# Powers of the state table on GpSimd, the second table moved up, and the last norm in pairs of tiles

**Trace summary.** The page is one execution under the profiler, slowest core; times in us unless marked ns, Lnnn a source line. Parts: engine busy times, 40 slices in busy tenths (PEclk is TensorE's granted clock), DMA queues, the critical chain, the costliest instruction groups (busy, mean ns, idle before and its releaser), DMA issues.

```text
span 2689.0 us, 38085 instructions
## 1 busy us (share of the span) xinstructions
PE 2626.8 (98%) x15914; PEld 2217.4 (82%) x15914; DVE 1473.8 (55%) x2218; ACT 1050.5 (39%) x1496; POOL 104.9 (4%) x118
## 2 busy tenths in 40 slices
PE   6999999999999999999999999999999999999997
PEld 3689888888898888888888888988889987988887
DVE  8868555565563333465555555834336676834335
ACT  4534222233242222365555554522224655522223
POOL 5610000000000000000000000000000000000000
PEclk8999999999999999999999999999999999999999
DMA  6074555422322222222222222232221122232220
GB/s 242 2 287 166 200 199 190 180 71 94 110 96 102 106 103 87 86 83 73 81 72 71 71 71 95 72 117 102 93 95 48 64 85 73 85 119 95 94 94 32
DMA packets 46246, 282.89 MB, mean 105 GB/s; under 512 B 6129, under 2 KB 8561, under 8 KB 20098
## 3 DMA queue, kind: packets, MB, share of 16 engines
q1 hardware_dynamic: 40146, 238.02, 25.3%
q0 software_dynamic: 5936, 42.51, 4.3%
HBM read 278.41 MB, written 2.10 MB: 104 GB/s over the span
## 4 chain that ended last, share of the span: by engine, by line
PE 84%; DVE 10%; ACT 3%; DMA 2%; issue 1%; POOL 0%; DVEq 0%; SPq 0%; ACTq 0%
PE PS L653 17%; PE PS L655 17%; PE PS L654 17%; PE PS L788 4%; PE PS L790 4%; PE PS L789 4%; PE PS L877 1%; PE PS L625 1%; PE PS L817 1%; PE PS L818 1%; PE PS L819 1%; PE PS L745 1%; PE PS L746 1%; PE PS L744 1%; DMA adab<-adaw 1%
## 5 line engine op out<-in xcount | busy, mean ns | idle before, releaser
L653 PE MATMUL PS<-Hl,Wh 128*128 128x512 f32 x1256 | 489.0, 389 | 0.8 <-DVE Wl L1563 0.7
L654 PE MATMUL PS<-Hh,Wl 128*128 128x512 f32 x1256 | 488.6, 389 | 0.0
L655 PE MATMUL PS<-Hh,Wh 128*128 128x512 f32 x1256 | 488.6, 389 | 0.0
L1140 ACT CAST Wh<-raw 128x2048 fp32r<-128x2048 f32 (+2 forms) x156 | 281.3, 1847 | 403.3 <-PE PS L655 380.7
L1563 DVE TENSOR_TENSOR Wl<-raw,Wh 128x2048 fp32r<-128x2048 f32 (+2 forms) x160 | 347.2, 2208 | 66.4 <-ACT Wh L1140 66.2
L653 PE MATMUL PS<-Gl,Wh 128*128 128x512 f32 x880 | 342.4, 389 | 0.0
L655 PE MATMUL PS<-Gh,Wh 128*128 128x512 f32 x880 | 342.3, 389 | 0.0
L654 PE MATMUL PS<-Gh,Wl 128*128 128x512 f32 x880 | 342.3, 389 | 0.0
L653 PEld LDWEIGHTS PS<-Hl,Wh 128*128 128x128 f32 x1256 | 235.7, 188 | 50.2 <-DVE Wl L1563 1.4
L655 PEld LDWEIGHTS PS<-Hh,Wh 128*128 128x128 f32 x1256 | 235.7, 188 | 49.0
L654 PEld LDWEIGHTS PS<-Hh,Wl 128*128 128x128 f32 x1256 | 235.8, 188 | 48.8
(11 more groups left out here) (435 smaller groups left out, 4785.1 us busy)
## 6 DMA issues: line engine op xcount, KB each, us to landing
raw<-wstream SPq DMA_DIRECT2D x152, 1024.0 KB, 5.9
raw<-wstream SPq DMA_DIRECT2D x64, 768.0 KB, 4.4
adab<-adaw POOLq DMA_DIRECT2D x40, 1024.0 KB, 5.6
raw<-wstream SPq DMA_DIRECT2D x20, 512.0 KB, 3.4
raw<-adap SPq DMA_DIRECT2D x4, 1024.0 KB, 10.6
ada_land<-adap SPq DMA_DIRECT2D x4, 1024.0 KB, 18.9
X<-xT SPq DMA_DIRECT2D x1, 2048.0 KB, 7.9
XU<-xU SPq DMA_DIRECT2D x1, 1536.0 KB, 15.5
```

What stands on the lines that cost most here:

```text
L653: mm(o, Wh[:, s, c0:c0 + P], xl[:, k, :], start=k == 0, stop=False)
L654: mm(o, Wl[:, s, c0:c0 + P], xh[:, k, :], start=False, stop=False)
L655: last = mm(o, Wh[:, s, c0:c0 + P], xh[:, k, :], start=False, stop=k == kt - 1)
L1140: nc.scalar.copy(w_high(p, h, widths[h]), raw[:, h, 0:widths[h]]).then_inc(split_h, 1)
```

**Starting point.**

- median of 3 runs: 2692.43 us (2692.06 to 2692.64)
- profiled execution, own time: 2690.77 us
- its span: 2689.0 us
- mean granted TensorE clock: 0.993
- busy: PE / DVE / ACT / POOL: 98% / 55% / 39% / 4%
- chain that ended last: PE / DVE / ACT / DMA: 84% / 10% / 3% / 2%

**Reference program.**

```python
def s5_mixer(h, a_re, a_im, log_step, b_re, b_im, c_re, c_im, d, w_out):
    lr = jnp.minimum(a_re.astype(f32), -1e-4)
    li = a_im.astype(f32)
    dt = jnp.exp(log_step.astype(f32))[:, None]
    mag = jnp.exp(lr * dt)
    abr = mag * jnp.cos(li * dt)
    abi = mag * jnp.sin(li * dt)
    den = lr * lr + li * li
    qr = ((abr - 1.0) * lr + abi * li) / den
    qi = (abi * lr - (abr - 1.0) * li) / den
    br, bim = b_re.astype(f32), b_im.astype(f32)
    bbar_re = qr[..., None] * br - qi[..., None] * bim
    bbar_im = qr[..., None] * bim + qi[..., None] * br
    ...

def layer_norm(x, g, b):
    xf = x.astype(F32)
    mu = jnp.mean(xf, axis=-1, keepdims=True)
    var = jnp.mean(jnp.square(xf - mu), axis=-1, keepdims=True)
    return ((xf - mu) * lax.rsqrt(var + LN_EPS) * g.astype(F32) + b.astype(F32)).astype(x.dtype)
```

**Modification.** The powers AP_ and QP move from VectorE to GpSimd, which starts them when VectorE has the first power. VectorE doubles the rotations meanwhile (k = 0 to 3, and half of k = 4), waits for the powers before the first table, and makes the second table `s5_f1(1)` and the first scaled input `s5_uu(0)` before the column work, where `s5_f1(1)` stood behind `s5_states(0)`. In the last norm VectorE works on two tiles in one operation and leaves the gain to ScalarE, which applies gain and bias in one activation. In the second half TensorE forms minus the mean in one product, and for tiles 4 to 7 the differences X - mean in PSUM by two products each (`centred`); ScalarE squares the mean; tiles 6 and 7 are finished on VectorE.

```diff
@@ tensor, end
-            norm_sums(8, 1)
+            b, c = norm_bank(8, 1), half(1)
+            pe.wait_ge(nm_xs, 2 * LN_INDEX[8] + 2)
+            mm(PS[:, b + 1, c], ones_d, nv[:, 0, c], start=True, stop=True).then_inc(nm_mean, 1)
+            pe.wait_ge(nm_sa, square_adds_done(8, 6, 1))
+            mm(PS[:, b, c], ones_d, SQA[:, c], start=True, stop=False)
+            pe.wait_ge(nm_sq, squares_done(8, 7, 1))
+            mm(PS[:, b, c], ones_d, sq[:, 1, c], start=False, stop=True).then_inc(nm_mm, 1)
+            pe.wait_ge(free_dve, N_PAIRS - 1)
+            for i in range(2):
+                mm(centred(i), ones_d, twice(nv[:, 0, c]), start=True, stop=False)
+                mm(centred(i), ident, X[:, 4 + 2 * i:6 + 2 * i, c], start=False, stop=True).then_inc(nm_ctr, 1)
@@ scalar, norm
+                    if n == 8:
+                        if h and k >= 4:
+                            t = centred(0)[:, k - 4, :]
+                        A(X[:, k, c], t, ACT.Identity, bias=shift(k), scale=LNP[:, 6, k:k + 1]).then_inc(nm_l, 1)
+                        continue
...
                     normed(n, 0, (6, 7), shift)
+                    if n == 8:
+                        act.wait_ge(nm_mean, 2 * LN_INDEX[8] + 2)
+                        A(mu[:, half(1)], PS[:, norm_bank(8, 1) + 1, half(1)], ACT.Square).then_inc(nm_m2, 1)
                     rsqrt_estimate(n, 1)
...
-                normed(n, 1, range(KT), shift)
+                normed(n, 1, range(KT - 2 if n == 8 else KT), shift)
@@ vector, opening
-            step(TS(pr[16], ar[:, 1, :], -1.0, None, ALU.add))
-            square(1)
...
-            products4(ar[:, 1:8, :], ai[:, 1:8, :], rep(QP[:, 0, 0, :], 7), rep(QP[:, 1, 0, :], 7), 7)
-            sums2(QP[:, 0, 1:8, :], QP[:, 1, 1:8, :], 7)
-            dve.sem_inc(s5_s["tab"], 1)
+            TS(pr[16], ar[:, 1, :], -1.0, None, ALU.add).then_inc(s5_s["rot1"], 1)
...
+            for k in range(4):
+                double(k, 0, 32)
             dve.wait_ge(nm_mm, 8)
             TS(PS[:, 7, :], PS[:, 7, :], RMS_EPS, None, ALU.add).then_inc(nm_v, 1)
-            for k in range(4):
-                double(k, 0, 32)
+            double(4, 0, 16)
...
             dve.wait_ge(bc_in, 16)
+            dve.wait_ge(s5_s["tab"], 1)
             s5_f1(0)
-            double(4, 0, 32)
+            double(4, 16, 32)
+            double(5, 0, 16)
             dve.wait_ge(s5_s["ru"], 1)
-            step(V_.tensor_copy(PS[:, 0, 448:], PS[:, 5, 0:NC_S5]))
-            double(5, 0, 16)
+            link(V_.tensor_copy(PS[:, 0, 448:], PS[:, 5, 0:NC_S5]))
+            dve.wait_ge(xu_in, 16)
+            s5_uu(0)
+            s5_f1(1)
...
-            dve.wait_ge(xu_in, 16)
-            s5_uu(0)
             dve.wait_ge(s5_s["sel"], 1)
...
             s5_states(0)
-            s5_f1(1)
@@ vector, last norm
+                    if n == 8:
+                        for k in (0, 2):
+                            step(TT(tmp[:, k:k + 2, c], X[:, k:k + 2, c], twice(mu[:, c]), ALU.subtract))
...
+            def last_pair(k):
+                c = half(0)
+                t = tmp[:, k % 4:k % 4 + 2, c]
+                if k >= 4:
+                    dve.wait_ge(nm_l, normed_done(8, k - 3, 0))
+                    link(TT(t, X[:, k:k + 2, c], twice(mu[:, c]), ALU.subtract))
+                TT(t, t, twice(Rn[:, c]), ALU.mult).then_inc(nm_t, 2)
+
+            def last_half():
+                b, c = norm_bank(8, 1), half(1)
+                dve.wait_ge(nm_mm, 8 + halves_done(8, 1))
+                dve.wait_ge(nm_m2, 1)
+                STT(nv[:, 2, c], PS[:, b, c], LN_EPS, mu[:, c], ALU.add, ALU.subtract).then_inc(nm_v, 1)
+                for k in (0, 2):
+                    step(TT(tmp[:, k:k + 2, c], X[:, k:k + 2, c], twice(PS[:, b + 1, c]), ALU.add))
+                dve.wait_ge(nm_r0, 1 + halves_done(8, 1))
+                newton(Rn[:, c], nv[:, 2, c], mu[:, c], nv[:, 1, c])
+                for k in (0, 2):
+                    TT(tmp[:, k:k + 2, c], tmp[:, k:k + 2, c], twice(Rn[:, c]), ALU.mult).then_inc(nm_t, 2)
+                for i in range(2):
+                    dve.wait_ge(nm_ctr, i + 1)
+                    ins = TT(centred(i), centred(i), twice(Rn[:, c]), ALU.mult)
+                    if i == 0:
+                        ins.then_inc(nm_t, 2)
+                    else:
+                        link(ins)
+                for k in (6, 7):
+                    TS(X[:, k, c], centred(1)[:, k - 6, :], LNP[:, 6, k:k + 1], LNP[:, 7, k:k + 1], ALU.mult, ALU.add).then_inc(nm_y, 1)
@@ vector, last_down
+                            if n == 8 and h == 1 and x == KT - 2:
+                                link(ins)
+                                STT(nv[:, 0, c], nv[:, 0, c], -1.0, X[:, KT - 1, c], ALU.mult, ALU.subtract).then_inc(nm_xs, 1)
@@ gpsimd
+            pool.wait_ge(s5_s["rot1"], 1)
+            square(1)
+            step(TTg(pr[18], pr[16], lr, ALU.mult))
+            step(TTg(pr[19], ai[:, 1, :], li, ALU.mult))
+            step(TTg(pr[20], ai[:, 1, :], lr, ALU.mult))
+            step(TTg(pr[21], pr[16], li, ALU.mult))
+            squared(1)
+            step(TTg(pr[18], pr[18], pr[19], ALU.add))
+            step(TTg(pr[20], pr[20], pr[21], ALU.subtract))
+            square(2)
+            step(TTg(QP[:, 0, 0, :], pr[18], pr[17], ALU.mult))
+            step(TTg(QP[:, 1, 0, :], pr[20], pr[17], ALU.mult))
+            squared(2)
+            square(4)
+            squared(4)
+            products4(ar[:, 1:8, :], ai[:, 1:8, :], rep(QP[:, 0, 0, :], 7), rep(QP[:, 1, 0, :], 7), 7)
+            sums2(QP[:, 0, 1:8, :], QP[:, 1, 1:8, :], 7)
+            pool.sem_inc(s5_s["tab"], 1)
...
-            pool.wait_ge(s5_s["tab"], 1)
             pool.wait_ge(bc_in, 16)
             s5_f(0)
```

More of the change, by code:

```diff
@@ L305, in build @@
         nm_xb = sem("nm_xb")
+        nm_m2, nm_ctr, nm_y = sem("nm_m2"), sem("nm_ctr"), sem("nm_y")
         acc_half = sem("acc_half")
@@ L325, in build @@
             "fir", "mods", "cact", "ab", "sel", "rn", "ru", "abu", "tab", "e", "f", "tr", "ftc", "kx", "kf", "inc",
-            "xin", "inter", "yi", "y", "gh", "gl", "xr", "us", "xu", "u", "f1", "row", "col", "rnp", "bb", "nc", "prm_a", "prm_v")}
+            "xin", "inter", "yi", "y", "gh", "gl", "xr", "us", "xu", "u", "f1", "row", "col", "rnp", "bb", "nc", "prm_a", "prm_v", "rot1")}
         lb_diff, lb_done = sem("lb_diff"), sem("lb_done")
@@ L431, in half_tile, with twice, centred @@
             return PS[:, 4 * (p % 2) + 2 * h + i // 2, (i % 2) * H2:(i % 2) * H2 + H2]
+        def twice(a):
+            return a.rearrange("p (o n) -> p o n", o=1).broadcast_to([P, 2, H2])
+        def centred(i):
+            return PS[:, 4 * (N_PAIRS % 2) + 2 + i, :].rearrange("p (m n) -> p m n", m=2)
         HID = {"A": 0, "CV": 22, "B": 30, "C": 52, "D": 84}
@@ L498, in _ @@
             for k in range(0, KT, 2):
-                sp.wait_ge(nm_l, normed_done(8, k + 1, 1))
+                if k < 6:
+                    sp.wait_ge(nm_l, normed_done(8, k + 1, 1))
+                else:
+                    sp.wait_ge(nm_y, 2)
                 sp.dma_start(out[:, k:k + 2, half(1)], X[:, k:k + 2, half(1)]).then_inc(out_done, 16)
@@ L1167, in normed @@
                     t = tmp[:, k % 4, c]
-                    if n < 8:
-                        A(Hh[:, k, c], t, ACT.Identity, bias=shift(k)).then_inc(nm_h, 1)
+                    if n == 8:
[3 more added lines that the diff above has]
+                        continue
+                    A(Hh[:, k, c], t, ACT.Identity, bias=shift(k)).then_inc(nm_h, 1)
                     if n in LN_INDEX:
-                        A(X[:, k, c], t, ACT.Identity, bias=shift(k)).then_inc(nm_xb if n < 8 else nm_l, 1)
+                        A(X[:, k, c], t, ACT.Identity, bias=shift(k)).then_inc(nm_xb, 1)
             def norm(n, shift=None):
@@ L1932, in rstd @@
                     STT(nv[:, 2, c], PS[:, b, c], eps, nv[:, 0, c], ALU.add, ALU.add).then_inc(nm_v, 1)
-                    for k in range(AHEAD):
-                        step(TT(tmp[:, k % 4, c], X[:, k, c], mu[:, c], ALU.subtract))
+                    if n == 8:
+                        for k in (0, 2):
+                            step(TT(tmp[:, k:k + 2, c], X[:, k:k + 2, c], twice(mu[:, c]), ALU.subtract))
+                    else:
+                        for k in range(AHEAD):
+                            step(TT(tmp[:, k % 4, c], X[:, k, c], mu[:, c], ALU.subtract))
                 else:
@@ L1951, in scaled @@
                     if k >= AHEAD:
-                        if n == 8 and k >= 4:
-                            dve.wait_ge(nm_l, normed_done(8, k - 4, h))
                         link(TT(t, X[:, k, c], mu[:, c], ALU.subtract))
@@ L1959, in scaled @@
                     STT(t, X[:, k, c], gain(k), Rn[:, c], ALU.mult, ALU.mult).then_inc(nm_t, 1)
+            def last_pair(k):
[21 more added lines that the diff above has]
+                        ins.then_inc(nm_t, 2)
```

(40 more changed lines are left out.)

**Estimate beforehand.** TensorE was taken to bound the kernel (98% busy), but to stand idle at the two ends changed. Savings of 3.2 + 1.7 + 1.2 = 6.1 us, less a little for sharing, gave 2686.8 us, range 2684.6 to 2690.0.

**Effect.** Run time stayed within half a per cent, down by 0.16%.

| | before | after |
|---|---|---|
| median | 2693.65 us (20 runs) | 2689.16 us (20 runs) |
| ratio | | 0.9984, interval 0.9978 to 0.9991 |
| profiled execution, span | 2689.0 us | 2685.7 us |
| mean granted TensorE clock | 0.993 | 0.994 |

One execution of each kernel took far longer than the others (5311 and 3619 us), and the ratio is taken from the others. The ratio is 4.3 us less (0.0016 x 2693.65), with an interval of 2.4 to 5.9 us. The two profiled spans differ by 3.3 us.

The account below looks back on a forecast made before the run.

Parts of the forecast that it names:

- the case without the clock's part: Whole kernel if the first products of states do not gain the 1.7 us from keeping 2.4 GHz: 2688.0 us.
- sharing: VectorE and GpSimd working side by side: a little taken off the 6.1 us sum of savings.
- The wait for the second table: Opening, behind the state scan: with the table done early the products start near 52.8 us, 3.2 us less.
- The clock: Opening, first 32 products of states: a gap of about 1.9 us keeps 2.4 GHz, 1.7 us more saved, chance 55%.
- The powers on GpSimd: Opening, beside the path: the powers take 12 us on GpSimd against 6.4 on VectorE, table ready near 26 to 27 us.
- The slack behind the first table: Opening, behind the table that waits for GpSimd's powers: 1.5 us of slack.
- The last norm: End: estimate about 1 us later, reciprocal to last tile 6.1 to about 3.5 us, stores cost 0.3: 1.2 us saved.
- That all of the opening's gain reaches the end: Both ends, where TensorE stands idle: what is taken off those chains comes off the whole time almost unchanged.

Follow-up runs that it names:

- the opening alone: The kernel before with the change's opening (powers on GpSimd, second table early) and the last norm as before: 2689.11 us, ratio 0.9985 (0.9976 to 0.9994).

**Why the prediction was right in its sum and wrong in one term.**

The forecast was 2686.8 us in a range of 2684.6 to 2690.0, that is 5.6 us less than the 2692.43 us known then; measured were 2689.16 us and a ratio of 0.9984, 4.3 us less. The chances were 0.50 for faster by over 0.2% and 0.46 for within 0.2%; the measured 0.16% is the second, and its interval (0.09 to 0.22%) just reaches the first. The time given for the case without the clock's part, 2688.0 us, leaves out the 0.5 us that the sum took off for sharing; by the same sum it would be 2688.5.

The main cause of the measured gain is the place of the second table (VectorE's part of Ft for the second tile, `s5_f1(1)`): it no longer stands between the first state scan and TensorE's first products of states. With that one line moved and all else as before the kernel took 0.9983 of the time before (0.9974 to 0.9992); with the change's opening but that line put back it took 1.0004 (0.9995 to 1.0013).

**The wait for the second table (forecast 3.2 us): right.** Before, the first products came 14.40 us after the first scaled input on VectorE, after the change 11.17: 3.23 us less.

**The clock (55% for 1.7 us): right.** The forecast was that the products keep 2.4 GHz when TensorE's gap shrinks from 4.6 us to about 2; it shrank to 1.5. The granted clock was 1.00 through the shorter gap instead of a mean of 0.75, and the 32 products took 1.96 us instead of 3.57. With the old gap left in place and filled with useless matmuls they took 1.89 us, though they then started 0.4 us later than before: it is TensorE's idleness that had cost it. The page "TensorE: Matmul & The Clock Gate" of the Trainium skill, section "What's actually happening", says that the throttled state is the default and activity lifts it; the filled gap agrees.

**The powers on GpSimd (12 us, ready at 26 to 27 us, beside the path): right.** They took 11.66 us against 6.22 on VectorE and ended at 26.31. The "GPSIMD Engine Reference" of the Trainium skill, section "Engine selection", puts two-input elementwise work at about twice VectorE's time; here it is 1.9 times. The move's use is to make room. With the powers left on VectorE and the table early, the column work (VectorE's short operations that make ABg for TensorE) came so late that the first scaled input slipped by 2.1 us, and the trace was ahead of the kernel before by 2.8 us at the second products, where the opening with the powers moved was ahead by 4.7. The timing can't separate these two (0.9983 and 0.9985), so this share rests on one trace each.

**The slack behind the first table (forecast 1.5 us): nearly used up.** The column work ended 1.4 us later than before and 0.56 us ahead of TensorE's need. The forecast took off about 0.5 us in all for sharing between VectorE and GpSimd. The early table's two products took 1.28 and 1.75 us instead of 0.7 each beside a busy GpSimd, 1.6 us more, and only the slack kept that off the path. With the powers on GpSimd but the table late, on the path, the same sharing made the table 1.6 us longer and the trace 1 us longer at the second products.

**The last norm (forecast 1.2 us): the step that failed.** The forecast was 1 us more ahead of the reciprocal, 6.1 us of tiles becoming 3.5, and 0.3 us more in the stores. Measured were 1.41 more, 6.11 becoming 3.80, and 0.73 more: 0.17 us saved. Each piece had the right sign and each missed on the same side, by 0.4, 0.3 and 0.4 us. In the first piece VectorE waited 1.50 us for the square of the mean, which stood behind two tiles in ScalarE's queue. The tiles were counted by VectorE's operations, but ScalarE ends last: its last six activations take 0.50 to 0.52 us each, not the 0.43 of three in a row before (1.31 us). The last four stores are issued within 2.80 us instead of 5.04, and the last one ends 3.42 us after its tile instead of 2.69. With the new norm alone the kernel took 1.0001 of the time before (0.9991 to 1.0010). With the square put ahead of the two tiles and nothing else changed, the stretch from the last addition to the end fell from 16.34 to 15.26 us, so that order was 1.1 us of the first piece; the kernel took 0.9977 (0.9967 to 0.9987), which the timing can't tell from the whole change's 0.9984.

**That all of the opening's gain reaches the end: neither shown nor refuted.** The trace after is ahead by 4.4 us at the second products and by 3.1 at the last addition to X; the opening alone goes from 4.7 to 3.1. But the stretch between these two points varies more than that, though almost all of it is code that no kernel here changes: 2603.7 us in the trace before, the shortest of the eight, and 2605.4, 2607.3 and 2607.3 in the three others with the table late; 2605.0, 2605.3, 2605.3 and 2609.0 in the four with it early. So the 1.3 to 1.6 us lost need no cause other than a short stretch in the one trace of the kernel before. The medians (4.3 and 4.0 us less) lie closer to the opening's gain in the traces.

**What to carry to other kernels.**

Look for work that stands between the end of a serial chain and the engine that waits for it but doesn't depend on that chain, and move that first: one line, without the big move to a slower engine, gave a gain (4.6 us) that the timing can't tell from the whole change's (4.3). Price TensorE's idle gaps twice, once as the wait and once as the time at 1.2 GHz behind it. When an engine gets a small new step on a critical chain, put it ahead of the independent tiles in its queue: here that order alone was worth 1.1 us in the trace. And look at which engine ends last: fewer operations on VectorE didn't shorten ScalarE's.

**What the runs showed of the hardware that was not expected.**

Two VectorE products of 128x512 whose inputs both lie in SBUF took 1.28 and 1.75 us beside a busy GpSimd, and 0.70 and 0.69 us where GpSimd stood still; GpSimd's own operations rose from 1.27 to 1.60 and from 1.06 to 1.39 us. The starts fit taking turns: VectorE's first product, begun at 36.14, ends 0.55 us after GpSimd's operation (36.87), and its second ends 0.54 us after the next one (38.55). The doublings of the rotation table, with one input in PSUM, kept their time beside GpSimd (0.69 and 0.68 us for 512 elements). "SBUF — State Buffer" of the Trainium skill, section "Who interferes with whom", says this: a VectorE instruction with two SBUF inputs contends with a GpSimd instruction that reads SBUF, and one with a single SBUF input, outside the two-port modes, doesn't. Its section "SBUF: two separate sides" adds that whichever of the two starts first has the shared port pair for its whole length. The trace agrees with both.

The kernel before already had one such meeting: the second product of its first table took 1.54 us (28.58) beside GpSimd. So where such a pair meets matters: early, it made the second table 1.6 us longer inside the slack; late, on the path, it made it as much longer, and 1 us of that was left at the second products.
